# Order of the token lists and the row transposes in a mixture-of-experts loop

**Profiler page.** The page is one execution under the profiler, slowest core; times in us unless marked ns, Lnnn a source line. Parts: engine busy times, 40 slices in busy tenths (PEclk is TensorE's granted clock), DMA queues, the critical chain, the costliest instruction groups (busy, mean ns, idle before and its releaser), DMA issues. The chain is left out here.

```text
span 1979.0 us, 28680 instructions
## 1 busy us (share of the span) xinstructions
PE 1698.7 (86%) x8348; PEld 1263.6 (64%) x8348; DVE 1442.7 (73%) x2040; ACT 1174.2 (59%) x1544; POOL 570.0 (29%) x452
## 2 busy tenths in 40 slices
PE   6838989999999999938899893899999999999991
PEld 5726666666666666626688772666666666666660
DVE  5556777778887888946557554778887887888883
ACT  2416667677776768830244341667776776767770
POOL 1123443434232223211000012443344422323322
PEclk9959899899999899978779996999999998899996
DMA  5736999999999999951120263799999999999983
GB/s 205 263 107 226 309 313 336 313 332 333 336 338 339 332 334 341 329 183 64 35 83 1 104 221 105 233 301 336 328 337 317 330 339 334 344 336 336 343 284 102
DMA packets 146550, 518.54 MB, mean 262 GB/s; under 512 B 19616, under 2 KB 21024, under 8 KB 146464
## 3 DMA queue, kind: packets, MB, share of 16 engines
q1 hardware_dynamic: 120128, 432.57, 59.5%
q0 software_dynamic: 26336, 84.96, 18.3%
HBM read 472.62 MB, written 49.28 MB: 264 GB/s over the span
## 5 line engine op out<-in xcount | busy, mean ns | idle before, releaser
L1310 PE MATMUL psum<-split,xT 128*96 128x512 f32 (+1 forms) x3744 | 966.8, 417 | 25.8 <-DVE xT L897 18.8
L886 DVE TENSOR_TENSOR split<-raw,split 128x1024 fp32r<-128x1024 f32 x780 | 908.6, 1218 | 12.8 <-ACT split L645 12.8
L1310 PEld LDWEIGHTS psum<-split,xT 128*96 128x96 f32 (+1 forms) x3744 | 655.9, 179 | 283.6 <-DVE xT L897 20.0
L645 ACT ACTIVATE split<-raw 128x1024 fp32r<-128x1024 f32 x780 | 766.9, 1053 | 19.7 <-PE psum L1310 19.7
L608 POOL DMA_INDIRECT sums<-xn,work x128 | 224.9, 1757 | 784.6 <-issue 778.7
L1310 PE MATMUL psum<-split,hT 128*96 128x512 f32 (+1 forms) x1632 | 403.4, 396 | 7.3 <-DVE hT L907 7.2
L1310 PEld LDWEIGHTS psum<-split,hT 128*96 128x96 f32 (+1 forms) x1632 | 268.0, 165 | 119.4 <-DVE hT L907 9.5
L650 ACT ACTIVATE xT<-psum 128x768 fp32r<-128x768 f32 (+1 forms) x144 | 119.7, 831 | 271.9 <-PE psum L1316 271.9
L732 ACT ACTIVATE xn<-psum,work 96x1024 f32<-96x1024 f32 x128 | 142.2, 1111 | 180.7 <-PE psum L1310 180.7
L897 DVE TENSOR_TENSOR xT<-psum,xT 128x384 fp32r<-128x384 f32 (+1 forms) x288 | 151.1, 566 | 102.7 <-ACT xT L650 102.3
L587 POOL DMA_INDIRECT xn<-rows,work x64 | 101.0, 1578 | 166.5 <-issue 150.0
(11 more groups left out here) (148 smaller groups left out, 1049.2 us busy)
## 6 DMA issues: line engine op xcount, KB each, us to landing
raw<-in_expert_w SPq DMA_DIRECT2D x768, 512.0 KB, 8.2
raw<-in_shared_w SPq DMA_DIRECT2D x12, 512.0 KB, 11.3
raw<-in_attn_wqkv SPq DMA_DIRECT2D x8, 768.0 KB, 7.1
rows<-work POOLq DMA_DIRECT2D x8, 512.0 KB, 4.1
sums<-xn POOLq DMA_DIRECT2D x8, 512.0 KB, 4.3
xn<-sums POOLq DMA_DIRECT2D x8, 512.0 KB, 4.9
raw<-in_attn_wo SPq DMA_DIRECT2D x8, 512.0 KB, 4.3
xn<-in_x SPq DMA_DIRECT2D x4, 512.0 KB, 11.1
```

What stands on the lines that cost most here:

```text
L645: act.activation(split_slot(slot)[:, 0, cols], raw_slot(slot)[:, cols], ACT.Copy).then_inc(S[l]["head"], 1)
L886: dve.tensor_tensor(w[:, 1, cols], raw_slot(slot)[:, cols], w[:, 0, cols].bitcast(F32), ALU.subtract).then_inc(S[l]["tail"], 1)
L1310: mm = pe.matmul(out_ap, stationary(a), moving(b), start=first and k == 0, stop=last and k == len(PASSES) - 1)
```

**Starting point.**

| what | value |
|---|---|
| time, median of 3 runs | 1989.09 us (1977.09 to 1997.88) |
| the profiled execution's own time | 1980.83 us |
| its span | 1979.0 us |
| TensorE matmul busy | 1698.7 us (86%) |
| VectorE busy | 1442.7 us (73%) |
| ScalarE busy | 1174.2 us (59%) |
| GpSimd busy | 570.0 us (29%) |
| mean granted TensorE clock | 0.894 |
| moved by DMA | 518.54 MB, mean 262 GB/s |

**Task.**

```python
D_MODEL, SEQ, DEPTH, N_EXPERTS, TOP_K, D_EXPERT = 1024, 512, 2, 64, 8, 256

def expert_block(args):
    e, toks, gs = args
    xb = x2[toks]
    hb = jax.nn.silu(xb @ w1[e]) * (xb @ w3[e])
    return (hb @ w2[e]) * gs[:, None]

yb = lax.map(expert_block, (block_e, row_t.reshape(n_blocks, MOE_BLOCK),
                            row_g.reshape(n_blocks, MOE_BLOCK)))
routed = jax.ops.segment_sum(yb.reshape(n_rows, -1), row_t, num_segments=t)
shared = (jax.nn.silu(x2 @ ws1) * (x2 @ ws3)) @ ws2
return routed + shared
```

**Modification.** In the stream of TensorE the four lists are made behind the row transposes of the next expert instead of ahead of them. In the stream of VectorE the sums over the lists come behind the row tails and the two w2 tails instead of ahead of them. Nothing else differs.

```diff
@@ -1033,10 +1033,6 @@
             def body(b, valid):
                 if valid(-1):
                     hidden_tail(l, b.after(-1), CAP)
-                if b.ring(4) == 0 and valid(4):
-                    listed_rows(b.after(4))
-                if b.ring(4) == 1 and valid(3):
-                    listed_gates(b.after(3))
                 if valid(1):
                     n = b.after(1)
                     if n.at(0):
@@ -1052,6 +1048,10 @@
                     slot, _ = weight_unit(b, 2)
                     for piece in range(PIECES):
                         matrix_tail(l, slot, piece, unit_count(b, 2, piece))
+                if b.ring(4) == 0 and valid(4):
+                    listed_rows(b.after(4))
+                if b.ring(4) == 1 and valid(3):
+                    listed_gates(b.after(3))
                 if valid(1) and not split_early(n):
                     slot, _ = weight_unit(n, 0)
                     for piece in range(PIECES):
@@ -1426,13 +1426,13 @@
                     pe.wait_ge(s["hidden"], n.times(1, 1))
                     pe.wait_ge(s["htail"], n.times(1))
                     transpose_hidden(CAP).then_inc(s["hTready"], 1)
-                if b.ring(4) == 0 and valid(4):
-                    four_listed(b.after(4))
                 if valid(1):
                     n = b.after(1)
                     pe.wait_ge(s_xg[l][n.ring(4)], n.turns(4, 16))
                     pe.wait_ge(s["xtail"], n.times(1))
                     transpose_rows(xg[n.ring(4)], CAP).then_inc(s["xTready"], 1)
+                if b.ring(4) == 0 and valid(4):
+                    four_listed(b.after(4))
                 if valid(0):
                     pe.wait_ge(s["xtail"], b.times(1, 1))
                     pe.wait_ge(s["tail"], b.times(3 * PIECES, PIECES * (-12 + 3 + 2)))
```

**Outcome.** The edit saved 3.8% of the run time.

The changed kernel takes 1910.95 us (median of 4 runs, 1910.21 to 1913.45), the kernel before 1993.49 us (median of its 4 runs, 1977.09 to 2008.64). The ratio is 0.9615, 95% interval 0.9551 to 0.9678: some 76 us less. The ratio leaves out the run of 2008.64 us as a slow one, since it lies over 1.5% above the fastest run of its kernel. The runs of the changed kernel lie within 3.3 us of one another, those of the kernel before within 31.6 us.

What follows compares the result with a forecast made beforehand. It took TensorE to bound the expert stages. Saving 0.55 us at each of 32 lists gave 18 us, and smoother transfers perhaps a few us more: 1967 us forecast, range 1920 to 1990.

Steps and rivals of the forecast that it cites:

- where the idle time of TensorE was: In the one step of four that makes token lists: 1.92 us ahead of the list matmuls, waiting for VectorE's one-hots.
- the transposes would fill part of it: At each list step, row transposes need nothing from VectorE's comparison, so they fall into TensorE's idle time; lists start unchanged.
- what ScalarE and VectorE get ahead is slack: ScalarE's 4.52 us wait for transposes and VectorE's 2.34 us for lists shrink, mostly without gain; TensorE rarely waits for them.
- TensorE's 1.1 us: At a list step, the first product starts right behind the lists, 1.1 us ahead of its 643.27.
- 0.55 us a list from TensorE's order: At 32 lists, 1.1 us of product come early but run at half speed, saving 0.55 us each: 18 us.
- a chance of one in four that the fall goes altogether: Around the lists, transposes keep TensorE's clock from falling: some 3 us a list, up to 100 us; one in four.
- late weights: Strongest opposite case: clock fall moves 1 us later, transfers at 0.98 make weights late by another half us a list: 2005 us.
- the transfer engines idle alike after each list: DMA engines, busy nearly 0.98 of the stage, idle partly after each list, so they allow more than they deliver.

**Why the prediction was wrong.**

It forecast 1967 us, from 0.55 us saved at each of 32 token lists, and a range that ended at 1920; 1910.95 was measured. Its direction was right; of the gain it had less than a third. The main cause of the outcome is two waits that went together. VectorE no longer waits, with its row tails and weight tails behind it, for the last gather of the four experts before: that wait was 68.9 us in the kernel before and is 14.2 us now. And TensorE does its row transposes while it waits for VectorE's comparison, which starts the first product 1.2 us sooner and, at half of the lists, shortens the stretch of the half clock behind it. Removing only the first wait, by a second set of columns for the row numbers with all orders as before, gave a ratio of 0.9805; adding TensorE's order to that gave 0.9606; the change itself 0.9615.

- **Right: where the idle time of TensorE was, and that the transposes would fill part of it.** Lists still start behind VectorE's comparison, the idle time before them is 1.26 us instead of 1.92, and the product starts 2.1 us behind the start of the lists instead of 3.3.
- **Wrong: that what ScalarE and VectorE get ahead is slack.** This step failed most. It was read from one list step in which VectorE waited only for TensorE's lists. At 14 of the 32 lists it then also waited for a gather, by up to 7.07 us. The period, the four steps from one making of the lists to the next, was over 45 us behind seven of these waits and reached 50.2 us, against 44.3 as a rule; in one of them TensorE idled 2.17 us a step later, for the hidden values. With VectorE's order alone changed the kernel took 1943.57 us against 1981.71, with no period over 44.5. That is 1.8% of the time, and the sum had no term for it.
- **Wrong: that TensorE's 1.1 us come through whatever VectorE does.** With TensorE's order alone the kernel was slower, ratio 1.0072. VectorE waited for the gather at 28 of its lists, 128.4 us in all, and what TensorE had won was lost there. TensorE's order by itself gives -0.7%, VectorE's 1.8%, both together 3.9%: TensorE's gain can be had only where VectorE no longer waits for the gather.
- **Mis-sized: 0.55 us a list from TensorE's order.** The term held that the product starts 1.1 us sooner, that the stretch at 1.2 GHz stays as it is, and that it eats half of the 1.1 us. Against the kernel with VectorE's order alone, the mean period of the 24 ordinary lists (past the first three of a layer, ahead of its last) fell from 44.3 to 43.1 us, by 1.3 instead of 0.55. Where the half clock still lasts 6.8 us, at 12 of them, the period is 43.3 to 44.0 us, 43.6 in the mean: 0.7 us won, near the term. At the other 12 it lasts 3.4 us and the period is 42.2 to 42.8, 42.5 in the mean: 1.1 us more, 13 us in all of the some 33 that lie between the two kernels. The prediction had this as a chance of one in four that the fall goes altogether; it was neither all nor nothing. The Trainium skill, page "TensorE: Matmul & The Clock Gate", Part 1, says that the gate has two states, 1.2 and 2.4 GHz, and that activity releases it. The traces agree on the two states: windows stand at 0.50 and 1.00, and mixed ones only at the borders.
- **Did not come: late weights.** The transfers, busy already, were named as what could take the gain back (2005 us). They went from a mean of 333 to 346 GB/s between 300 and 700 us, and the waits of TensorE's weight loads for weight tails there went from 3.1 to 2.5 us. The transfers did not take the gain back; with eight more small transposes in TensorE's idle time ahead of the lists the changed kernel still gained 1.3%. Nor did the transfer engines idle alike after each list, as the prediction had it: in the kernel before their share was 0.72, at 247 GB/s, in the 10 us from a list with the late gather on (371 to 381 us), and 1.02, at 347 GB/s, from one without it on (507 to 517 us).

Why the gather lands late is read from the traces, not tested. In the kernel before, its issue on GpSimd takes 1.5 to 1.8 us at 16 of 32 lists. In 10 of the 14 late cases it takes 7.3 to 7.6 us, and in the other four it is the issue just ahead of it that takes 8.0 to 9.5. Counted over the trace with TensorE's order alone: where an indirect issue was the fourth one begun within one stretch of VectorE's work without a pause, it was slow (over 3 us) in 24 of 25 cases, and 27 of the 30 slow gather issues ended 0.4 to 0.6 us behind the start of VectorE's next pause (546.18 + 7.40 = 553.58, VectorE's pause began at 553.05). That suggests a loop: VectorE waits for the gather, falls behind, then works two steps without a pause, the next gather is issued late, and VectorE waits for it again. VectorE's new order, or the second set of columns, breaks it: with either alone, 2 of 32 issues of that gather are slow, and 24 with TensorE's order alone. The Trainium skill, page "GPSIMD Engine Reference", section "Key points", says that GpSimd shares its SBUF interfaces with VectorE and that they contend where VectorE reads two SBUF inputs; the weight tails are such instructions, so the traces are in line with it, but most issues beside the same tails took under 2 us, in the changed kernel 5 of 7 such fourth issues were not slow, and no run here took the tails' form away. What decides between the two stays open. That the number of late gathers also makes the 31.6 us spread of the kernel before is likely (with the second set of columns the runs lie within 4.1 us) but was not seen run by run.

**What to carry to other kernels.**

Before calling a wait slack, list that instruction's waits over the whole stage: one step shows the ordinary case, and here VectorE waited for a gather at 14 of 32 lists. In an in-order stream a small instruction that waits for a transfer belongs behind the work that others need, or needs a second buffer; only then does a gain on the busiest engine reach the end. Where TensorE idles for a us or two beside tiny matmuls, count what the fallen clock costs behind it, and shorten the stretch between two products as well as filling it.

**What was not expected of the hardware.**

- Eight small transposes, 0.8 us, put into TensorE's idle time changed nothing where 5.5 us lay between two products (ratio 0.9814 against 0.9816) and took 1.3% off where 4.3 us did (0.9494 against 0.9615).
- The issue of an indirect transfer on GpSimd took mostly 1.0 to 2.0 us, or up to 9.5 us; with TensorE's order alone, 27 of 30 slow issues of a gather ended 0.4 to 0.6 us behind the start of a pause of VectorE.
- Moving the token lists in TensorE's stream alone starts the first product 1.2 us sooner and yet made the kernel 0.7% slower.
